# Two light seats, the second and the sixth, in place of three in an expert stage that streams its weights

## The chip, the cores and the metric

The kernel runs on one core of one Trainium2 chip. The metric is the device time of one execution in microseconds (us), as the median of several runs. Lower is better. Engines are named as the profile names them: PE is TensorE (PEld its weight loads), DVE is VectorE, ACT is ScalarE, POOL is GpSimd, and SP issues the transfers.

## The reference, cut to what matters

The program is a two-layer backbone over 256 latent tokens of width 1024. The first layer has attention, a pooling mixer and a dense SwiGLU. The second has Fourier mixing and then a mixture of eight experts, of which each token uses two:

```python
logits = (h @ router_w).astype(jnp.float32)
top_v, top_i = lax.top_k(logits, TOP_K)                 # TOP_K = 2, N_EXPERTS = 8
top_p = jax.nn.softmax(top_v, axis=-1)
...
for e in range(N_EXPERTS):
    y = y + gates[..., e:e + 1] * swiglu(h, w1[e], w3[e], w2[e])
```

All is float32. One expert has three matrices of 1024 x 3584 elements. With the inputs given, the eight experts, from the first to the last, are chosen by 45, 81, 70, 57, 48, 58, 78 and 75 tokens.

## The kernel before

**Seats and slots.** The experts are run one after the other in eight *seats*. Each seat takes the weights of one expert and the tokens that chose it, gathered into *slots* in groups of 32 (`QUAD`). A heavy seat has `CAP = 96` slots, which are three groups. A light seat has `LIGHT_CAP = 64`, which are two. `LIGHT_PLACES = (1, 3, 7)` makes the second, fourth and eighth seat light. The seats are counted from 0 here as in the code: seats 1, 3 and 7. Expert 0 always gets order 0, and the others are ordered by falling load (orders 1 to 7 for 81, 78, 75, 70, 58, 57 and 48 tokens). `SEAT_ORDER` says which order sits in which seat: before, seats 1, 3 and 7 hold the experts with 58, 57 and 48 tokens. An expert with more tokens than its seat has slots would need a further round over all eight experts; with these loads there is one round.

Seats 0 to 3 are unrolled. Seats 4 to 7 are the body of a loop that runs once per further group of four seats, here once; which of its four seats is light is said by `LIGHT_IN_LOOP`. Ahead of seats 0 and 4, `gather` (L2264 on PE) picks the tokens of the next four seats into `x_group`.

**The steps of a seat.** The weights of an expert are cut into 42 pieces of 1 MB. A seat works through twelve steps: `up(0,0)`, `up(0,1)`, `down(3)` of the seat before, `up(1,0)`, `up(1,1)`, `down(0)`, `up(2,0)`, `up(2,1)`, `down(1)`, `up(3,0)`, `up(3,1)`, `down(2)`. Their step numbers are 0 to 11. Steps 2, 9 and 10 have two pieces, all others four. Between `up(1,0)` and `up(1,1)` PE *combines* the output of the seat before into the residual (L2274, 16 matmuls). `up` (L2294) waits until all pieces of its step have landed. `down` (L2307) waits piece by piece. The number of their matmuls goes with the groups of slots:

```python
for k in range(4):
    for g in range(slots_of(light)):       # 3 groups, or 2 in a light seat
        ...
        for c in range(4):
            last = mm(bank[g][c * QUAD:(c + 1) * QUAD, 0:count * P], ...)
...
for m, (j, n, g, c, opens) in enumerate(DOWN_LIGHT if light else DOWN):   # 8 or 12 matmuls per piece
```

So an `up` of four pieces is 48 * 2 = 96 rows in the trace when heavy (the weights are float32, and each matmul of the source shows as two instructions) and 64 when light.

**The order of the loads.** SP issues the pieces in the order of the steps. They land in 16 places of the buffer `ring`, four for each step modulo four. A step's load is issued only when the step four before it is done, as its pieces take the same places. This is the wait at L594:

```python
for step, (q, count) in STEP_PIECES.items():
    sp.wait_ge(e_used, STEPS * i + (step - FOURS))     # FOURS = 4
    for at in range(count):
        load(step, before if step == STEP_LAST else e, at, q + at)
```

Once per seat a table of 256 KB is loaded too. ACT (L1002) and DVE (L1658, L1662) turn the sums of an `up` into the hidden values that `down` reads. After seat 7 there is a last `down(3)`, a combine and the final norm.

Of the kernel before, what the change touches and what calls it, by code (L numbers as in the profile page):

```python
# [40 lines left out]
TRIPLES = CAP // QUAD  # L41
GROUP = 4
LIGHT_CAP = 64
LIGHT_PLACES = (1, 3, 7)
LIGHT_IN_LOOP = (3,)
SEAT_ORDER = (0, 5, 1, 6, 2, 3, 4, 7)
MAX_ROUNDS = 3
TABLE = EXPERTS * (MAX_ROUNDS + 1)

# [91 lines left out]
def constants():  # L141
# [3 lines left out]
    def put(name, a):  # L145
        con[:a.shape[0], CON[name][0]:CON[name][1]] = a
# [16 lines left out]
    for place in range(EXPERTS):  # L163
        opening = LIGHT_CAP if place in LIGHT_PLACES else CAP
        later = LIGHT_CAP if place % GROUP in LIGHT_IN_LOOP else CAP
        first[1:, place] += opening + later * np.arange(MAX_ROUNDS)
    assert all((first[-1] - 1)[place] >= min(T, 2 * T // max(order, 1)) for place, order in enumerate(SEAT_ORDER))
    put("first_slot", np.tile(first.reshape(1, -1), (P, 1)))
    put("tie", np.tile(np.concatenate([[float(P * T)], -np.arange(1.0, EXPERTS)]), (P, 1)))
    put("seat_order", np.tile(np.array(SEAT_ORDER, np.float32), (P, 1)))  # L170
    put("eps", np.full((P, 1), EPS))
# [41 lines left out]
def build(nc, vec_d, con_d, rope_d, x_d, ctx_d, ada_d, mixa_d, mixb_d, attn_d, mixout_d, ffn_d,  # L213
          dft_d, fnet_d, router_d, moe_d, out_d):
    ctx = ExitStack()
    with ctx:
# [520 lines left out]
        def _(act):  # L737
# [249 lines left out]
            def take_y(i, step):  # L987

                act.wait_ge(e_used, STEPS * i + step)
                act.wait_ge(spread_taken, i)  # L990
                for n in range(2):
                    nc.scalar.activation(y_parts[0][:, n * 512:(n + 1) * 512], bank[3 + n][:, :], ACT.Copy,  # L992
                                         scale=slot_gate[:, n:n + 1]).then_inc(y_high[n], 1)
# [10 lines left out]
            def expert(i, first, light):  # L1004

                gates(i, 0, first, light)
                if not first:
                    take_y(i, STEP_LAST)
                gates(i, 1, first, light)
                gates(i, 2, first, light)  # L1010
                gates(i, 3, first, light)
# [4 lines left out]
            for j in range(GROUP):  # L1016
                expert(j, j == 0, j in LIGHT_PLACES)
            act.wait_ge(loops_ready, 1)
            groups = act.value_load(loops[0:1, 0:1], min_val=EXPERTS // GROUP, max_val=EXPERTS // GROUP * MAX_ROUNDS)
            with nc.Fori(1, groups, engines=bass.OrderedEngineSet([act.engine]), hint_back_edge=True) as group:  # L1020
                take_gathered(group)
                for j in range(GROUP):
                    expert(GROUP * group + j, False, j in LIGHT_IN_LOOP)
            take_y(GROUP * groups, 0)
# [7 lines left out]
        def _(dve):  # L1032
# [580 lines left out]
            def group_picks(group):  # L1613

                spots = [P, GROUP, CAP]
                for t in range(2):
                    ins = nc.vector.tensor_tensor(pick_group[:, t, :].rearrange("p (a b) -> p a b", a=GROUP),
                                                  C("slot_of")[:, P:P + CAP].unsqueeze(1).to_broadcast(spots),
                                                  rank_at[:, t, bass.ds(GROUP * group, GROUP)].unsqueeze(2).to_broadcast(spots),
                                                  ALU.is_equal)  # L1620
                ins.then_inc(group_picked, 1)
# [42 lines left out]
            def expert(i, first, light):  # L1664

                hidden(i, 0, light)
                if first:
                    take_tables()
                else:
                    take_y(i)  # L1670
                    for pair in range(4):
                        dve.wait_ge(part_ready[pair], i)
                        add_part(pair)
                    take_spread(i, light)
                hidden(i, 1, light)
                hidden(i, 2, light)
                if first:
                    take_spread(i, light)
                hidden(i, 3, light)
# [4 lines left out]
            for j in range(GROUP):  # L1684
                expert(j, j == 0, j in LIGHT_PLACES)
            groups = dve.value_load(loops[0:1, 0:1], min_val=EXPERTS // GROUP, max_val=EXPERTS // GROUP * MAX_ROUNDS)
            group_picks(1)
            with nc.Fori(1, groups, engines=bass.OrderedEngineSet([dve.engine]), hint_back_edge=True) as group:
                take_gathered(group)
                for j in range(GROUP):  # L1690
                    expert(GROUP * group + j, False, j in LIGHT_IN_LOOP)
                group_picks(group + 1)
# [14 lines left out]
        def _(pe):  # L1707
# [591 lines left out]
            def down(phase, turned, i, step, light):  # L2299

                pe.wait_ge(e_turned, turned)
                for at in range(2 if phase == 3 else 4):
                    landed_wait(i, step, at)
                    source = landed(step, at).rearrange("p (j n) -> p j n", j=2)
                    for m, (j, n, g, c, opens) in enumerate(DOWN_LIGHT if light else DOWN):
                        blk = 2 * at + j
                        last = mm(bank[3 + n][c * QUAD:(c + 1) * QUAD, :],  # L2307
                                  hiddenT[phase % 2][:, g, blk * QUAD:(blk + 1) * QUAD],
                                  source[:, j, n * 512:(n + 1) * 512],
                                  start=(phase == 0 and at == 0 and opens),  # L2310
                                  stop=(phase == 3 and at == 1 and (light or m in DOWN_ENDS)), skip_group_check=True)
                last.then_inc(e_used, 1)
# [6 lines left out]
            def expert(i, j, first, group, light, light_before):  # L2319

                if j == 0:
                    pe.wait_ge(x_first, KD // 2 * group + 2)
                    pe.wait_ge(x_second, KD // 2 * group + 2)
                up(i, j, 0, 0, first, light)
                if j == 0:
                    pe.wait_ge(x_first, KD // 2 * (group + 1))
                    pe.wait_ge(x_second, KD // 2 * (group + 1))
                up(i, j, 0, 1, first, light)
                if not first:
                    down(3, PHASES * TRIPLES * i, i, STEP_LAST, light_before)  # L2330
                up(i, j, 1, 0, first, light)
                if first:
                    turn_tables()
                else:
                    pe.wait_ge(part_added[3], i)
                    for pair in range(4):
                        combine(i, pair)
                up(i, j, 1, 1, first, light)
                pe.wait_ge(part_added[3], i + 1)
                if first:  # L2340
                    pe.wait_ge(tables_taken, 1)
                down(0, PHASES * TRIPLES * i + 3, i, STEP_OF["down", 0], light)
                up(i, j, 2, 0, first, light)
                up(i, j, 2, 1, first, light)
                down(1, PHASES * TRIPLES * i + 6, i, STEP_OF["down", 1], light)
                up(i, j, 3, 0, first, light)
                up(i, j, 3, 1, first, light)
                down(2, PHASES * TRIPLES * i + 9, i, STEP_OF["down", 2], light)
# [3 lines left out]
            for j in range(GROUP):  # L2352
                expert(j, j, j == 0, 0, j in LIGHT_PLACES, j - 1 in LIGHT_PLACES)
            pe.wait_ge(loops_ready, 1)
            groups = pe.value_load(loops[0:1, 0:1], min_val=EXPERTS // GROUP, max_val=EXPERTS // GROUP * MAX_ROUNDS)
            with nc.Fori(1, groups, engines=bass.OrderedEngineSet([pe.engine]), hint_back_edge=True) as group:
                pe.wait_ge(part_added[3], GROUP * group)
                gather(group)
                for j in range(GROUP):
                    expert(GROUP * group + j, j, False, group, j in LIGHT_IN_LOOP, (j - 1) % GROUP in LIGHT_IN_LOOP)  # L2360
            turns = GROUP * groups
            down(3, PHASES * TRIPLES * turns, turns, 0, GROUP - 1 in LIGHT_IN_LOOP)
            for pair in range(4):
# [71 lines left out]
```

## Time and profile before

| what | value |
|---|---|
| median of 3 runs | 1260.18 us (1259.77 to 1260.21) |
| the profiled execution, its own time | 1262.11 us |
| its span in the trace | 1260.3 us |
| PE busy | 1190.3 us (94%), of it 524.7 us L2294 and 260.1 us L2307 |
| PEld busy | 633.6 us (50%) |
| DVE / ACT busy | 429.4 us (34%) / 222.9 us (18%) |
| bytes moved | 459.58 MB, 365 GB/s over the span |
| loads of expert pieces | 336 of 1024 KB |
| mean granted clock of PE | 0.985 |

The span is what the trace covers; the run's own time is 1.81 us longer. Busy shares are averages over stages with different limits. The expert stage begins at about 392 us, with the first gather.

### The profile page before, as it was taken

To read this page: it belongs to the slowest core of one execution; us is meant where nothing else is said; L and a number is where in the kernel's file an instruction comes from. 1 tells how busy PE (TensorE), PEld (TensorE's weight loads), DVE (VectorE), ACT (ScalarE), POOL (GpSimd) and SP (SyncE) were. 2 spreads that over 40 slices of the span, in tenths; PEclk is the share of its full clock that TensorE was granted. 3 is DMA by queue.
4 is the path that set the end of the run, shared out by engine and by line. 5 is a ranking of instruction groups with operands and counts; after the bars stand their busy time and mean duration, and the time that the engine had idled before them with its cause. 6 is when DMAs were issued, how large, how long until landed. Compare 5 with 4: busy or idle time off the path is not lost.

```text
span 1260.3 us, 25948 instructions
## 1 busy us (share of the span) xinstructions
PE 1190.3 (94%) x11365; PEld 633.6 (50%) x11365; DVE 429.4 (34%) x853; ACT 222.9 (18%) x375; POOL 16.8 (1%) x34
## 2 busy tenths in 40 slices
PE   8999999999999999987899987899999999999796
PEld 6757999999995334323233432423333343333233
DVE  4588799999765001200120020112002001200203
ACT  4375534333443000000000000000000000000002
POOL 0400000000000000000000000000000000000000
PEclk9999999999999999989899998999999999999999
DMA  9963798988754889999999999999999999999994
GB/s 391 355 242 107 283 394 337 373 332 344 273 198 173 354 325 401 414 420 421 419 420 419 410 421 421 420 419 421 395 419 420 392 401 416 421 370 410 421 421 193
DMA packets 60828, 459.58 MB, mean 365 GB/s; under 512 B 6960, under 2 KB 7344, under 8 KB 9392
## 3 DMA queue, kind: packets, MB, share of 16 engines
q1 hardware_dynamic: 60720, 457.95, 89.4%
q8 instruction: 91, 1.49, 0.5%
q14 instruction: 17, 0.14, 0.0%
HBM read 456.81 MB, written 1.11 MB: 363 GB/s over the span
## 4 chain that ended last, share of the span: by engine, by line
PE 61%; DMA 17%; DVE 14%; SPq 4%; issue 3%; ACT 1%; DVEq 0%; ACTq 0%
PE bank L2294 31%; DMA ring<-in_moe 15%; PE bank L2307 15%; DVE work L1109 6%; DVE split L1093 4%; PE bank L1834 4%; SPq L594 4%; DMA ring<-in_ada 2%; PE bank L1906 1%; PE bank L1726 1%; PE bank L2274 1%; SPq L638 1%; DVE ring L1383 1%; DVE split L1394 1%; PE bank L2042 1%
## 5 line engine op out<-in xcount | busy, mean ns | idle before, releaser
L2294 PE MATMUL bank<-ring,work 128*32 128x512 f32 (+1 forms) x5376 | 524.7, 548 | 47.1 <-DMA ring<-in_moe 44.2
L2294 PEld LDWEIGHTS bank<-ring,work 128*32 128x32 f32 x5376 | 180.7, 111 | 384.1 <-issue 357.8
L2307 PE MATMUL bank<-ring,moe 128*32 128x512 f32 x2352 | 260.1, 592 | 4.0 <-DMA ring<-in_moe 4.0
L1658 DVE TENSOR_TENSOR moe<-moe,bank 128x256 f32<-128x256 f32 (+1 forms) x84 | 28.1, 384 | 624.4 <-ACT moe L1002 624.4
L2307 PEld LDWEIGHTS bank<-ring,moe 128*32 128x32 f32 x2352 | 78.3, 110 | 176.6 <-issue 162.3
L1002 ACT ACTIVATE moe<-bank 128x256 f32<-128x256 f32 (+1 forms) x84 | 24.4, 357 | 757.9 <-PE bank L2294 757.9
L2127 PE MATMUL bank<-split 128*128 128x256 f32 x1024 | 125.4, 283 | 0.8 <-DVE split L1093 0.7
L2127 PEld LDWEIGHTS bank<-split 128*128 128x128 f32 x1024 | 123.7, 192 | 1.6 <-DVE split L1093 1.2
L1093 DVE TENSOR_TENSOR split<-ring,split 128x2048 fp32r<-128x2048 f32 x33 | 75.5, 2289 | 7.3 <-ACT split L910 3.2
L1109 DVE SCALAR_TENSOR_TENSOR work<-ring,condp,work 128x512 f32<-128x512 f32 x98 | 73.6, 751 | 4.1
L910 ACT ACTIVATE split<-ring 128x2048 fp32r<-128x2048 f32 x31 | 59.3, 1914 | 74.9 <-PE bank L2127 72.6
L2117 PE MATMUL bank<-split 128*128 128x256 f32 x480 | 59.4, 283 | 0.0
L2117 PEld LDWEIGHTS bank<-split 128*128 128x128 f32 x480 | 58.3, 192 | 0.4 <-issue 0.4
L1834 PE MATMUL bank<-split 128*128 128x256 f32 x384 | 47.5, 284 | 0.0
L1644 DVE SCALAR_TENSOR_TENSOR xT<-bank,ada,xT 128x256 f32<-128x256 f32 x64 | 25.9, 476 | 62.9 <-PE bank L2274 62.9
L1834 PEld LDWEIGHTS bank<-split 128*128 128x128 f32 x384 | 46.4, 192 | 1.4 <-issue 1.4
L1048 DVE TENSOR_TENSOR split<-ring,split 128x1024 fp32r<-128x1024 f32 (+1 forms) x24 | 27.8, 1174 | 7.5 <-ACT split L755 7.2
L755 ACT ACTIVATE split<-ring 128x1024 fp32r<-128x1024 f32 (+1 forms) x24 | 24.0, 1017 | 32.9 <-PE bank L1834 18.2
L1662 DVE STREAM_TRANSPOSE moe<-moe 128x256 f32<-128x256 f32 (+1 forms) x84 | 28.2, 382 | 0.0
L1906 PE MATMUL bank<-split 128*128 128x256 f32 x168 | 25.8, 305 | 1.1 <-ACT split L784 0.9
L1906 PEld LDWEIGHTS bank<-split 128*128 128x128 f32 x168 | 21.6, 190 | 4.0 <-issue 3.5
L1636 DVE SCALAR_TENSOR_TENSOR split<-bank,small,split 128x512 fp32r<-128x512 f32 x16 | 11.3, 746 | 34.0 <-ACT split L992 34.0
(277 smaller groups left out, 617.4 us busy)
## 6 DMA issues: line engine op xcount, KB each, us to landing
ring<-in_moe SPq DMA_DIRECT2D x336, 1024.0 KB, 18.2
ring<-in_ffn SPq DMA_DIRECT2D x16, 2048.0 KB, 8.0
ring<-in_ada SPq DMA_DIRECT2D x28, 1024.0 KB, 7.0
ring<-in_ada SPq DMA_DIRECT2D x10, 2048.0 KB, 10.6
ring<-in_mixout SPq DMA_DIRECT2D x2, 2048.0 KB, 9.3
ring<-in_fnet SPq DMA_DIRECT2D x2, 2048.0 KB, 8.9
ring<-in_mixa SPq DMA_DIRECT2D x2, 1024.0 KB, 15.2
tail<-tables SPq DMA_DIRECT2D x8, 256.0 KB, 18.2
```

Source lines behind the costliest of these rows:

```text
L594: sp.dma_start(landed(step, at), moe_d[e, q]).then_inc(piece_in[step % FOURS][at], 16)
L910: nc.scalar.activation(high_d[:, q % SPLITS_DENSE, :], piece_view(q), ACT.Copy).then_inc(high_ready, 1)
L1093: nc.vector.tensor_tensor(low_d[:, q % SPLITS_DENSE, :], piece_view(q), plain(high_d[:, q % SPLITS_DENSE, :]), ALU.subtract).then_inc(low_ ...
L1109: ins = nc.vector.scalar_tensor_tensor(out=total, in0=half_view(h)[:, k, :], scalar=weight, in1=total, op0=ALU.mult, op1=ALU.add)
L1658: nc.vector.tensor_tensor(gate_e[:, g, 0:n], gate_e[:, g, 0:n], bank[g][:, n:2 * n], ALU.mult).then_inc(e_hidden, counts_for(light, g))
L1662: nc.vector.transpose(hiddenT[phase % 2][:, g, 0:n], gate_e[:, g, 0:n]).then_inc(e_turned, counts_for(light, g))
L1834: last = mm(bank[banks[c // 2]][:, (c % 2) * T:(c % 2) * T + T], parts[left][:, k, j * P:(j + 1) * P], source[right][:, k0 + k, :], start= ...
L1906: last = mm(out, parts[left][:, k, lo:hi], h_in[right][:, k0 + k, 0:n], start=((left, right) == PRODUCTS[0] and k0 + k == 0 and opens), st ...
L2117: last = mm(bank[FFN_BANKS[k // 2]][:, (k % 2) * T:(k % 2) * T + T], w[:, j, k * P:(k + 1) * P], hidden_parts[g % 2][:, right, j, :], star ...
L2127: last = mm(bank[kind == "w3"][:, j * T:(j + 1) * T], w[:, k, j * P:(j + 1) * P], h_parts[:, right, k, :], start=(n == 0 and j == 0 and k ...
L2294: last = mm(bank[g][c * QUAD:(c + 1) * QUAD, 0:count * P], x_group[:, 4 * half + k, j * CAP + g * QUAD:j * CAP + (g + 1) * QUAD], source[: ...
L2307: last = mm(bank[3 + n][c * QUAD:(c + 1) * QUAD, :], hiddenT[phase % 2][:, g, blk * QUAD:(blk + 1) * QUAD], source[:, j, n * 512:(n + 1) * ...
```

## The change

Seat 1 stays light, seats 3 and 7 become heavy, and seat 5 becomes light. The three constants that say this change, and nothing else does:

```diff
-LIGHT_PLACES = (1, 3, 7)
-LIGHT_IN_LOOP = (3,)
-SEAT_ORDER = (0, 5, 1, 6, 2, 3, 4, 7)
+LIGHT_PLACES = (1, 5)
+LIGHT_IN_LOOP = (1,)
+SEAT_ORDER = (0, 6, 1, 2, 3, 7, 4, 5)
```

In seats 0 to 7 the groups of slots were 3, 2, 3, 2, 3, 3, 3, 2 (21 in all) and are now 3, 2, 3, 3, 3, 2, 3, 3 (22). The light seats 1 and 5 hold the experts with 57 and 48 tokens. The expert with 58 tokens sits in seat 7, with 96 slots. The bytes that are loaded and the order of the steps stay as they were. The tables that tell slots from tokens (`first_slot`) are made from the same constants.

## Rows read from the trace of the kernel before

**Rows 1.** The page, section 2: 40 slices of 31.5 us each.

```profile
PE   8999999999999999987899987899999999999796
...
DMA  9963798988754889999999999999999999999994
GB/s 391 355 242 107 283 394 337 373 332 344 273 198 173 354 325 401 414 420 421 419 420 419 410 421 421 420 419 421 395 419 420 392 401 416 421 370 410 421 421 193
```

**Rows 2.** Busy time by stretch: us, PE, PEld, DVE, ACT, POOL, clock, DMA share, GB/s.

```profile
602.00:715.00 113.00, 112.07 (x1120) 38.72 (x1123) 13.50 (x40) 4.69 (x14) 0.00 (x0) 0.98 1.01 418
715.00:802.00 87.00, 75.15 (x725) 26.96 (x720) 12.10 (x34) 3.69 (x10) 0.00 (x0) 0.94 1.01 419
...
842.00:953.00 111.00, 111.00 (x1128) 38.06 (x1132) 12.09 (x38) 3.79 (x13) 0.00 (x0) 1.00 1.00 413
953.00:1063.00 110.00, 110.00 (x1120) 37.62 (x1116) 13.50 (x40) 4.33 (x14) 0.00 (x0) 1.00 0.99 406
1063.00:1168.00 105.00, 103.67 (x1063) 35.49 (x1056) 13.48 (x39) 5.67 (x15) 0.00 (x0) 1.00 0.98 402
1168.00:1248.00 80.00, 66.66 (x635) 24.68 (x636) 12.04 (x34) 4.56 (x11) 0.00 (x0) 0.96 0.92 382
```

**Rows 3.** Timeline of PE, seats 2 to 4: start, us, what, idle before.

```profile
601.87 22.66 PE L2294 MATMUL bank<-ring,work 128*32 128x512 f32 x192 [8.27 <-DMA ring<-in_moe]
...
639.34 2.18 PE L2274 MATMUL bank<-split 128*128 128x256 f32 x16
...
713.63 13.92 PE L2294 MATMUL bank<-ring,work 128*32 128x512 f32 x128
...
735.92 8.47 PE L2294 MATMUL bank<-ring,work 128*32 128x512 f32 x64 [3.22 <-DMA ring<-in_moe]
...
765.72 8.93 PE L2294 MATMUL bank<-ring,work 128*32 128x512 f32 x64 [5.35 <-DMA ring<-in_moe]
775.65 7.08 PE L2294 MATMUL bank<-ring,work 128*32 128x512 f32 x64 [1.00 <-DMA ring<-in_moe]
...
805.36 1.92 PE L2307 MATMUL bank<-ring,moe 128*32 128x512 f32 x16 [0.56 <-DMA ring<-in_moe]
807.21 6.08 PE L2264 MATMUL bank<-split 128*128 128x384 f32 x32
815.49 20.81 PE L2294 MATMUL bank<-ring,work 128*32 128x512 f32 x192 [2.19 <-DMA ring<-in_moe]
...
841.90 10.51 PE L2294 MATMUL bank<-ring,work 128*32 128x512 f32 x96 [2.18 <-DMA ring<-in_moe]
852.34 2.18 PE L2274 MATMUL bank<-split 128*128 128x256 f32 x16
```

**Rows 4.** Timeline of PE, seats 5 and 6.

```profile
962.80 2.17 PE L2274 MATMUL bank<-split 128*128 128x256 f32 x16
...
1037.08 20.78 PE L2294 MATMUL bank<-ring,work 128*32 128x512 f32 x192
1057.68 5.33 PE L2307 MATMUL bank<-ring,moe 128*32 128x512 f32 x48
...
1073.24 2.17 PE L2274 MATMUL bank<-split 128*128 128x256 f32 x16
```

**Rows 5.** Timeline of PE, seat 7 and the last matmuls of the stage.

```profile
1147.53 13.92 PE L2294 MATMUL bank<-ring,work 128*32 128x512 f32 x128
...
1197.74 9.66 PE L2294 MATMUL bank<-ring,work 128*32 128x512 f32 x64 [6.01 <-DMA ring<-in_moe]
...
1238.21 1.92 PE L2307 MATMUL bank<-ring,moe 128*32 128x512 f32 x16 [0.56 <-DMA ring<-in_moe]
...
1243.13 1.92 PE L2307 MATMUL bank<-ring,moe 128*32 128x512 f32 x16 [0.51 <-DMA ring<-in_moe]
```

**Rows 6.** The chain that ended last, where the stage begins: start, us, what.

```profile
392.53 5.07 PE bank L2264 x26
397.60 20.78 PE bank L2294 x192
```

## The prediction

> **What bounds the kernel now.** I read first the slices of the page, then the busy time by seat, then PE's timeline seat by seat. In the slices [rows 1] the first third is a mixture of stages that the change doesn't touch. From the sixteenth slice on, both PE and the transfers look full: PE shows 9 nearly everywhere and the transfers stand at about 420 GB/s. Averages can't say which of the two sets the end, so I went by seat.
>
> A seat must bring in 42 pieces of 1 MB, 44.04 MB, and a small table. In seats 2 and 3 the transfers run without a pause at 418 and 419 GB/s [rows 2]. One seat's worth at this pace is read off two waits for the same step: step 3 of seat 3 starts when its last piece has landed, at 735.92, and step 3 of seat 4 at 841.90 [rows 3]. That is **106.0 us of transfers per seat**, heavy or light.
>
> PE's own pace is read where it never waits. The combine of seat 5 starts at 962.80 and that of seat 6 at 1073.24 [rows 4], with PE busy in the whole of the stretch [rows 2]: **110.44 us per heavy seat**. Of these, 2.1 us are the combine. The rest goes with the groups of slots: two heavy `up`s take 20.78 us for 192 instructions, two light ones 13.92 us for 128, and both are 0.108 to 0.109 us each [rows 4, 5]. So one group is worth (110.44 - 2.1)/3 = **36.1 us** of PE, and a light seat would need 74.3 us.
>
> So a heavy seat is bound by PE (110.4 against 106.0), and a light one by transfers (106.0 against 74.3). A light seat in the trace shows it: in seat 3, PE waits 3.22 and 5.35 us before single `up`s [rows 3], and in seat 7, 6.01 us [rows 5]. The last seat is light, and so the kernel ends on transfers: the last pieces are eaten as they land, one matmul group of 1.92 us for each, up to 1243.13 [rows 5].
>
> What links the two is the ring. While PE is the slower one, SP waits for places, and the transfers slacken: 413, 406 and 402 GB/s in seats 4, 5 and 6 [rows 2], against 419. They can be only so far ahead, and what they could have brought beyond this is lost for good.
>
> **The change part by part.** Seats 0, 1 and 2 keep their forms, so all stays as it is up to the combine of seat 2 at 639.34 [rows 3]. From here I follow PE.
>
> 1. Seat 3 is now heavy. From combine to combine it takes a heavy seat's 110.44 us, if the pieces are there. They are: the one at issue is step 3, which lands at 735.9 [rows 3] and isn't needed before 639.34 + 110.44 - 10.4 = 739.4; the next, step 6, lands at 765.7 and is needed one combine and two steps of 10.3 us behind the combine's start, at 772.5. Combine of seat 3: 749.78.
>
> 2. Seat 4 is heavy as before, but now PE comes to it late, with the pieces waiting. Before, the gather of 6.08 us [rows 3] lay inside the time in which PE would have waited for the first pieces of seat 4 anyway (it still waited 2.19 us behind it, up to 815.49). That cover is gone, and the gather is paid in full. Its price is 6.08 us from its row. The other bound is 8.3 us, if the 2.19 us behind it were really a wait for the copies into `x_group`; the row names the transfers, and behind the opening gather the `up` follows at once, at 397.60 [rows 6], so I take 6.08. Combine of seat 4: 749.78 + 110.44 + 6.08 = 866.30.
>
> 3. From a combine to the start of the next seat's step 0 is 1037.08 - 962.80 = 74.28 us [rows 4]. Seat 5 starts at 940.58. It is now light and comes after three heavy seats, as seat 7 did before, with the ring as full as the waits at L594 let it be. From the start of seat 7 to its last piece of step 11 was 1238.21 - 1147.53 = 90.68 us [rows 5]. I take this for seat 5. The other light seat, seat 3, with an emptier ring, took 805.36 - 713.63 = 91.73 us [rows 3], which gives the upper bound. Last piece of seat 5: 1031.26.
>
> 4. Seat 6 has to wait for its four first pieces. Behind seat 3 this was 815.49 - 805.36 = 10.13 us [rows 3]. Start of seat 6: 1041.39. From there to the combine is 639.34 - 601.87 = 37.47 us as in seat 2, or 852.34 - 815.49 = 36.85 as in seat 4 [rows 3]. Seat 2 had the longer wait in front of it, as seat 6 will, since there is no gather to fill it: 37.47. Combine of seat 6: 1078.86.
>
> 5. Seat 7 is heavy: combine at 1078.86 + 110.44 = 1189.30, end of its step 11 at + 74.28 = 1263.58. The last `down(3)` has three groups, 5.33 us [rows 4]: the last matmul ends at 1268.91. Before, it ended at 1243.13 + 1.92 = 1245.05 [rows 5]. What comes after it (copy, combine, norm, store) is the same, 15.2 us.
>
> The sum is 1268.91 - 1245.05 = **+23.9 us**. On the span of 1260.3 this is 1284.2, on the profiled execution's own 1262.11 it is 1286.0, and on the median of the runs shown, which lies 1.9 us lower, 1260.18 + 23.9 = **1284.1 us**.
>
> Against the 36.1 us of PE that one more group takes, 12.2 us stay hidden, in waits that PE no longer has. What is left comes from where the light seats sit: behind the last of them PE now has two heavy seats to do at its own pace.
>
> Other engines: ACT and DVE work on three groups in place of two in one more seat, but they are busy 4 to 14 us of a heavy seat's 110 [rows 2], behind PE's sums and ahead of its next step. That costs nothing; no heavy seat of before shows a wait of PE for them. The bytes are the same, and with 57, 48 and 58 tokens in seats of 64, 64 and 96 slots no further round is run.
>
> PE's clock: in seats 4 and 5 it is 1.00 with PE never idle, in the stretches with light seats 0.94 to 0.98 [rows 2], since an `up` after a wait runs partly at the lower of its two levels (1.2 in place of 2.4 GHz): 9.66 us behind 6.01 us of idleness, 7.08 us otherwise [rows 3, 5]. One light seat fewer means fewer of these slow restarts, but they lay in time in which PE was ahead of the transfers, and those that remain are inside the stretches taken in parts 3 and 4. The Trainium skill (TensorE: Matmul & The Clock Gate, section HAM oscillation) says that a wait for transfers drops the clock and makes the next tile start cold, so that fewer waits would be a gain. By this rule alone the change would save the 2.58, 1.85 and 1.39 us that such restarts cost in seats 7 and 3; the trace agrees with the slow restart, but the time isn't on the path. The sum has no term for it.
>
> **The rivals.**
>
> *The transfers keep their lead (about 1270).* If they weren't held up in the heavy seats 3 and 4, the first pieces of seat 6 would land two saturated seats after those of seat 4, at 815.49 + 2 * 106.0 = 1027.5, not 1041.4. Then all that follows is 13.9 us earlier: 1270.2. For it: at 842 to 953, right behind a light seat, they still ran at 413 GB/s. Against it: 406 and 402 in the seats after, and a ring whose short steps 9 and 10 leave fewer pieces ahead. Between this and the forecast lie partial cases.
>
> *Nothing is to be seen (1260).* This is the one on the other side. The transfers set the end before, the bytes are the same, and the added PE work is hidden behind them. It is so if a heavy seat really needs less than 106.0 us of PE; that is the point from which it decides. The Trainium skill has a rule that speaks for it (Perfetto Trace Analysis, section Identifying the Most-Contended Engine): PE's busy share says little about its headroom, and one should look at the busy share of the weight loads. By this rule PE at 37.62 us of weight loads in 110 us would have ample room. Against it stands that two seats in a row take 110.4 us each without a wait, and that the time goes down with the number of instructions in the light ones.
>
> *PE loses its clock or gets into contention (above 1290).* PE would run from the combine of seat 2 to the start of seat 5, 301 us, without a pause, and again for the last 227 us. Before, it ran so from 841.90 to beyond 1147.53, at 1.00 [rows 2]. If it lost a twentieth of the last 227 us, it would be 11 us, 1295. Nothing in the profile speaks for it.
>
> **How the numbers follow.** The forecast has 0.86, a lead kept in full or mostly (below 1277) 0.06, beyond 1290 0.05, nothing to be seen or faster 0.03. The terms with two ends move the sum by -0.6 to +3.3 us (gather +2.2, light seat +1.1, restart -0.6). Below, I go half the way to the first rival, as the lead is the one quantity that I take over from another seat: 1277. Above, to 1290. Slower by over 0.2% (2.5 us, about what a measurement of this kernel can tell from no change) has 0.97, within it 0.02, faster 0.01.
>
> **What would show it.** Right: PE's timeline is the same up to the combine of seat 2. The combines of seats 3, 4, 6 and 7 start near 749.8, 866.3, 1078.9 and 1189.3. The gather is followed by an `up` without a wait. Seats 3 and 4 and seats 6 and 7 show no wait for `ring<-in_moe` behind step 3, and the last `down`s come without waits, with transfers done some 15 to 20 us before the end. GB/s falls under 410 in seats 3, 4 and 7. It would be wrong if PE waited for pieces in seats 3 or 7, if seat 6 started well before 1041, or if heavy seats took other than 110.4 us.

## The result, and the profile after

The changed kernel takes **1283.80 us** (median of 4 runs, 1283.16 to 1284.83), the kernel before 1260.12 us in the same comparison: 23.7 us more, a ratio of 1.0189 (95% interval 1.0172 to 1.0207). The prediction was 1284.1 us.

First the page of the changed kernel. These are the lines that answer to [rows 1], now with slices of 32.1 us, and the two costliest groups of PE.

```profile
span 1283.0 us, 26684 instructions
...
PE   8999999999999999976999999999997979999997
...
DMA  9963798898555879999999999999799999999981
GB/s 393 353 235 117 286 392 339 344 362 326 222 231 222 356 318 404 421 420 421 420 421 418 417 421 384 403 407 416 306 411 422 419 420 420 421 410 419 421 354 35
...
L2294 PE MATMUL bank<-ring,work 128*32 128x512 f32 (+1 forms) x5632 | 545.9, 545 | 39.6 <-DMA ring<-in_moe 37.1
...
L2307 PE MATMUL bank<-ring,moe 128*32 128x512 f32 x2464 | 271.0, 592 | 2.2 <-DMA ring<-in_moe 2.2
```

There are 256 more matmuls at L2294 and 112 more at L2307, one group of slots. What matters is the end of the lines: before, the transfers ran full up to the last slice but one (421, then 193 GB/s); now they fall to 354 and 35 GB/s in the last two slices while PE stays at 9 and then 7 (before, the last slice of PE had a 6). In the middle they dip to 306.

PE's timeline of the changed kernel (start, us, instructions, idle before with what ended it) answers to [rows 3 to 5]:

```profile
602.54 22.99 PE L2294 MATMUL bank<-ring,work 128*32 128x512 f32 x192 [8.24 <-DMA ring<-in_moe]
...
639.20 2.17 PE L2274 MATMUL bank<-split 128*128 128x256 f32 x16
...
749.65 2.17 PE L2274 MATMUL bank<-split 128*128 128x256 f32 x16
...
824.04 6.07 PE L2264 MATMUL bank<-split 128*128 128x384 f32 x32
830.04 20.81 PE L2294 MATMUL bank<-ring,work 128*32 128x512 f32 x192
...
866.23 2.17 PE L2274 MATMUL bank<-split 128*128 128x256 f32 x16
...
940.52 13.92 PE L2294 MATMUL bank<-ring,work 128*32 128x512 f32 x128
...
990.60 16.91 PE L2294 MATMUL bank<-ring,work 128*32 128x512 f32 x128 [6.02 <-DMA ring<-in_moe]
...
1030.70 1.92 PE L2307 MATMUL bank<-ring,moe 128*32 128x512 f32 x16 [0.56 <-DMA ring<-in_moe]
1040.84 22.30 PE L2294 MATMUL bank<-ring,work 128*32 128x512 f32 x192 [8.22 <-DMA ring<-in_moe]
...
1077.64 2.17 PE L2274 MATMUL bank<-split 128*128 128x256 f32 x16
...
1188.09 2.17 PE L2274 MATMUL bank<-split 128*128 128x256 f32 x16
...
1252.07 15.63 PE L2307 MATMUL bank<-ring,moe 128*32 128x512 f32 x144
1269.30 1.70 PE L2274 MATMUL bank<-split 128*128 128x256 f32 x12 [1.59 <-DVE split L1636]
```

Read it by the combines (the rows of L2274). That of seat 2 stands at 639.20, as before (639.34). Seats 3 and 4 then follow without a wait: 749.65 and 866.23. The gather of 6.07 us has an `up` right behind it, at 830.04; before, there was a wait of 2.19 us for pieces in that place [rows 3]. The light seat 5 waits for pieces down to its last one at 1030.70, and seat 6 for its first ones, 8.22 us. From 1079.74 on no PE row of the stage has a wait for pieces; the one wait left, 1.59 us for DVE ahead of the last combine, stands in the kernel before as well. The last row of `down`s is one block of 144 instructions, where the kernel before took its last pieces one at a time, as they landed [rows 5]. The last matmul of the stage ends at 1252.07 + 15.63 = 1267.70, against 1245.05.

The busy time by stretch of the changed kernel (us, PE, PEld, DVE, ACT, POOL, clock, DMA share, GB/s), to be read beside [rows 2]. The first two run from the combine of seat 2 to that of seat 4, the third is the rest of seat 4, the fourth the light seat 5, and the last one runs from the combine of seat 6 to that of seat 7.

```profile
640.00:750.00 110.00, 110.00 (x1119) 37.30 (x1118) 13.48 (x40) 4.69 (x14) 0.00 (x0) 1.00 1.01 419
750.00:866.00 116.00, 116.00 (x1152) 42.74 (x1150) 17.00 (x46) 7.01 (x18) 0.00 (x0) 1.00 0.98 402
866.00:941.00 75.00, 75.00 (x796) 27.14 (x796) 10.00 (x32) 2.49 (x9) 0.00 (x0) 1.00 0.90 370
941.00:1041.00 100.00, 80.19 (x772) 28.28 (x768) 11.23 (x32) 3.69 (x10) 0.00 (x0) 0.95 1.01 417
...
1079.00:1189.00 110.00, 110.00 (x1118) 37.30 (x1118) 13.05 (x40) 4.69 (x14) 0.00 (x0) 1.00 1.01 417
```

The combine lies inside a seat, between its fourth and its fifth step, so these stretches are no seats. Cut by seats, the heavy seats 3, 4, 6 and 7 (the last one up to the end of its transfers) read:

```profile
713.00:824.00 111.00, 111.00 (x1128) 37.74 (x1120) 14.52 (x42) 4.69 (x14) 0.00 (x0) 1.00 0.99 408
830.00:941.00 111.00, 111.00 (x1129) 37.95 (x1132) 14.12 (x41) 4.72 (x15) 0.00 (x0) 1.00 0.94 383
1041.00:1152.00 111.00, 110.37 (x1108) 37.05 (x1108) 13.51 (x40) 4.69 (x14) 0.00 (x0) 0.99 1.01 418
1152.00:1249.00 97.00, 97.00 (x972) 32.73 (x968) 12.21 (x34) 4.08 (x11) 0.00 (x0) 1.00 0.98 403
```

The lead of the transfers is lost in seats 3 and 4: PE is busy all the time, and the transfers slacken to 408 and 383 GB/s. SP's waits from 866 to 941 us, by releaser (total, times, longest), are all for steps of PE, 65.3 us of 75:

```profile
SPq L594 <- PE bank L2294: 41.6, 6, 10.4
SPq L594 <- PE bank L2307: 23.7, 3, 9.2
```

SP also waits at L594 where the transfers run full (81.7 us of the 110 from 640 to 750), so its waits alone don't show a full ring. Together with the fall in GB/s they speak for it, and the runs with late loads below test it.

### The profile page after: what moved, and what is told of

Its sections match the earlier page's. It is cut to its first block, busy times and chain, and to the rows that moved or that the text cites. A ratio compares the mean times of both kernels' runs of the same rounds, so it can differ in the third digit from the quotient of the medians.

```text
span 1283.0 us, 26684 instructions
## 1 busy us (share of the span) xinstructions
PE 1223.5 (95%) x11733; PEld 643.6 (50%) x11733; DVE 431.7 (34%) x861; ACT 224.3 (17%) x379; POOL 17.2 (1%) x34
## 4 chain that ended last, share of the span: by engine, by line
PE 68%; DVE 13%; DMA 12%; SPq 3%; issue 2%; ACT 1%; DVEq 0%; ACTq 0%
PE bank L2294 35%; PE bank L2307 17%; DMA ring<-in_moe 11%; DVE work L1109 6%; DVE split L1093 4%; PE bank L1834 4%; SPq L594 3%; PE bank L1906 2%; PE bank L1726 1%; PE bank L2274 1%; PE bank L2264 1%; DVE ring L1383 1%; DVE split L1394 1%; PE bank L2042 1%; DVE work L1107 0%
## 5 line engine op out<-in xcount | busy, mean ns | idle before, releaser
L2294 PE MATMUL bank<-ring,work 128*32 128x512 f32 (+1 forms) x5632 | 545.9, 545 | 39.6 <-DMA ring<-in_moe 37.1
L2294 PEld LDWEIGHTS bank<-ring,work 128*32 128x32 f32 x5632 | 186.2, 111 | 391.7 <-issue 363.1
L2307 PE MATMUL bank<-ring,moe 128*32 128x512 f32 x2464 | 271.0, 592 | 2.2 <-DMA ring<-in_moe 2.2
L2307 PEld LDWEIGHTS bank<-ring,moe 128*32 128x32 f32 x2464 | 81.7, 110 | 182.2 <-issue 174.3
```

Source lines behind the costliest of these rows:

```text
L2294: last = mm(bank[g][c * QUAD:(c + 1) * QUAD, 0:count * P], x_group[:, 4 * half + k, j * CAP + g * QUAD:j * CAP + (g + 1) * QUAD], source[: ...
L2307: last = mm(bank[3 + n][c * QUAD:(c + 1) * QUAD, :], hiddenT[phase % 2][:, g, blk * QUAD:(blk + 1) * QUAD], source[:, j, n * 512:(n + 1) * ...
```

## The experiments

The theory: the stage is a race between PE (110.4 us per heavy seat) and the transfers (106.0 us per seat), tied together by a ring of four steps, and what sets the end is the longest path through both. The rivals: only the number of groups counts; the transfers set the time wherever PE waits; the loss comes from the gather alone, or from something within PE.

**Where the light seats sit.** Four other arrangements were run, each an edit of the three constants.

*Light seats 1 and 7* (22 groups):

```diff
-LIGHT_PLACES = (1, 5)
-LIGHT_IN_LOOP = (1,)
-SEAT_ORDER = (0, 6, 1, 2, 3, 7, 4, 5)
+LIGHT_PLACES = (1, 7)
+LIGHT_IN_LOOP = (3,)
+SEAT_ORDER = (0, 6, 1, 3, 2, 4, 5, 7)
```

> Light seats 1 and 7, 22 groups of slots as in the changed kernel, the second light seat last. Theory (PE's pace behind the last light seat decides; the place matters): PE as in the changed kernel up to the combine of seat 4 at 866.3, then two heavy seats, start of seat 7 at 866.3 + 110.44 + 110.44 + 74.28 = 1161.5, its last piece of step 11 90.68 us later, end of the last matmul at 1259.0, which is 13.9 us behind the kernel before: 1274 us. Rival (only the number of groups matters): as the changed kernel, 1283.8 us.

Measured: 1272.63 us, ratio to the kernel before 1.0100 (1.0083 to 1.0117). *Light seats 1, 3 and 5* (21 groups, `LIGHT_PLACES = (1, 3, 5)`, `LIGHT_IN_LOOP = (1,)`, `SEAT_ORDER = (0, 5, 1, 6, 2, 7, 3, 4)`):

> Light seats 1, 3 and 5: 21 groups of slots as before, but the last light seat is the sixth. Theory: as before up to the combine of seat 4 at 852.3, start of seat 5 at 926.6, last piece of step 11 at 1017.3, seat 6 at 1027.4, its combine at 1064.9, that of seat 7 at 1175.3, last matmul ends at 1254.9: 9.9 us behind the kernel before, 1270 us. Rival (only the number of groups matters): 1260.1 us, no change.

Measured: 1272.43 us, ratio 1.0092 (1.0076 to 1.0109).

Both change a small part of the computation. In seat 4, PE picks the form of the `down(3)` of seat 3 by `(j - 1) % GROUP in LIGHT_IN_LOOP`, and this fits only when seats 3 and 7 have the same form. So the first leaves out seat 3's third group in that step, and the second adds a third group that isn't seat 3's. Both were run again with the form taken from the seat itself:

```diff
-    expert(GROUP * group + j, j, False, group, j in LIGHT_IN_LOOP, (j - 1) % GROUP in LIGHT_IN_LOOP)
+    expert(GROUP * group + j, j, False, group, j in LIGHT_IN_LOOP, (j - 1 if j else GROUP - 1) in (LIGHT_IN_LOOP if j else LIGHT_PLACES))
```

> Light seats 1 and 7 again. In the first run of this arrangement the down(3) that runs in seat 4 had the light form though the seat before it was heavy, so a third of seat 3's last block (16 rows, 1.7 us of PE) was left out of the output; here it has the heavy form. Theory: the 1.7 us are on PE's path between two heavy seats, so the time goes up by 1.7 us to 1274.3 us, as worked out for that run, 1274. Rival (the step is covered): 1272.6 us as there.

> Light seats 1, 3 and 5 again. In the first run of this arrangement the down(3) that runs in seat 4 had the heavy form behind the light seat 3, so it added a third group of slots that holds nothing of that seat; here it has the light form. Theory: seat 4 waits for its step 3 behind it in any case, so the 1.7 us are covered: 1.1 us of them at most can be seen, 1271.3 to 1272.4 us. Rival: 1270.7 us, the whole 1.7 less.

Measured: 1274.05 us (ratio 1.0106, 1.0089 to 1.0123) and 1271.65 us (1.0092, 1.0074 to 1.0110). The sizes are those of the theory, though steps of 1 to 2 us are no larger than these intervals.

*Light seats 3 and 7* (22 groups, `LIGHT_PLACES = (3, 7)`, `LIGHT_IN_LOOP = (3,)`, `SEAT_ORDER = (0, 1, 2, 6, 3, 4, 5, 7)`):

> Light seats 3 and 7, 22 groups. Theory: seats 1 and 2 at PE's pace, start of seat 3 at 723.2, its last piece of step 11 at 813.8, the gather behind it covered by the wait for the pieces of seat 4, combine of seat 4 at 860.8 against 852.3 before, and from there all as before: 8.5 us, 1268.6 us. That is 5.4 us less than with light seats 1 and 7, of which the gather's cover is 6.1. Rival (only the number of groups matters): 1283.8 us.

Measured: 1268.35 us, ratio 1.0060 (1.0043 to 1.0076).

*Light seats 0, 3, 5 and 7* (20 groups, `LIGHT_PLACES = (0, 3, 5, 7)`, `LIGHT_IN_LOOP = (1, 3)`, `SEAT_ORDER = (0, 3, 1, 5, 2, 6, 4, 7)`):

> Four light seats, 0, 3, 5 and 7: 20 groups; seat 0 holds expert 0 with 45 tokens. Theory: seat 0 frees its places faster and the transfers, held up in it before, run full from about 405 us; start of seat 4 near 799 (before 815.5), of seat 6 near 1011, of seat 7 near 1123, last matmul ends near 1220.6: 24 us less than before, 1236 us, bound by transfers nearly throughout. Rival (the kernel before is bound by transfers already, and more light seats can't help): 1260 us. Rival (only the number of groups matters, 36.1 us of PE each and 23.7 of it seen): 1236 as well, so that this run tells only the first rival apart.

Measured: 1241.49 us, ratio 0.9851 (0.9835 to 0.9867). This beats both kernels. All of them together:

| light seats | groups | expected, us | measured, us |
|---|---|---|---|
| 1, 3, 7 (before) | 21 | | 1260.1 |
| 1, 5 (the change) | 22 | 1284.1 | 1283.8 |
| 1, 7 | 22 | 1274 | 1274.1 |
| 3, 7 | 22 | 1268.6 | 1268.4 |
| 1, 3, 5 | 21 | 1270 | 1271.7 |
| 0, 3, 5, 7 | 20 | 1236 | 1241.5 |

The expected times are those of the first run of each arrangement, the measured ones of 1, 7 and 1, 3, 5 those with the forms taken from the seat. Three arrangements with the same 22 groups and the same bytes differ by 15.4 us, and two with 21 groups by 11.5 us. That the number of groups alone counts is ruled out. Moving the last light seat from the sixth place to the eighth gives 9.7 us back (1283.8 to 1274.1). Moving the first one from seat 1 to seat 3 gives 5.7 more (to 1268.4): behind seat 3 the gather falls into a wait for pieces again, and the 6.1 us of the gather are about what is gained. PE's rows there, with light seats 3 and 7:

```profile
813.87 6.07 PE L2264 MATMUL bank<-split 128*128 128x384 f32 x32
822.14 20.81 PE L2294 MATMUL bank<-ring,work 128*32 128x512 f32 x192 [2.20 <-DMA ring<-in_moe]
```

The four light seats came out 5 us slower than expected, but much faster than before. Their PE rows show both ends of the gain:

```profile
396.16 13.94 PE L2294 MATMUL bank<-ring,work 128*32 128x512 f32 x128
...
458.43 3.66 PE L2294 MATMUL bank<-ring,work 128*32 128x256 f32 x64 [2.02 <-DMA ring<-in_moe]
...
478.38 22.23 PE L2294 MATMUL bank<-ring,work 128*32 128x512 f32 x192 [8.20 <-DMA ring<-in_moe]
...
799.73 10.51 PE L2294 MATMUL bank<-ring,work 128*32 128x512 f32 x96 [2.21 <-DMA ring<-in_moe]
...
1221.42 1.92 PE L2307 MATMUL bank<-ring,moe 128*32 128x512 f32 x16 [0.53 <-DMA ring<-in_moe]
```

Seat 0 is so fast that it waits for pieces before it ends. Seat 4 starts at 799.73, not 815.49, as expected (near 799). Ahead of seat 4 both kernels have the same ten groups and two light seats, only in other places (0 and 3, not 1 and 3): these 15.8 us are gained by moving one light seat to the start, with no group fewer. The last piece is taken at 1221.42, 21.7 us before that of [rows 5], so the stage ends at 1223.3 where 1220.6 was expected. That is 2.7 us of the miss. The other 2.7 us lie between profile and runs: the profiled executions are 1262.11 - 1240.42 = 21.7 us apart, the medians 19.0, as the profiled one of before was 1.6 us above its median and this one 1.1 us below.

**No waits for pieces: what a group costs in itself.** In both kernels only the first half of most pieces was loaded. PE's instructions are unchanged.

```diff
-    sp.dma_start(landed(step, at), moe_d[e, q]).then_inc(piece_in[step % FOURS][at], 16)
+    cols = PIECE // 2 if piece_slot(step, at) < 14 else PIECE
+    sp.dma_start(landed(step, at)[:, 0:cols], moe_d[e, q][:, 0:cols]).then_inc(piece_in[step % FOURS][at], 16)
```

> The kernel before, with only the first half of each piece loaded (but for the pieces in the last two places of the ring, which are loaded whole), so that the output isn't the reference's; PE's work is unchanged. Theory: a seat's transfers are 23 MB and take under 60 us, under the 74.3 us of a light seat, and PE never waits. The expert stage then takes PE's own time: 502.3 + 3 * 74.3 + 4 * 110.44 + 6.1 + 5.2 = 1178 for the last matmul in place of 1245, so 1193 us. Rival (PE's rows hide a bound of their own other than waits for pieces): well above 1193.

> The changed kernel, with the same half loads, so that the output isn't the reference's. Theory: without waits for pieces nothing hides a group of slots, and the difference to the kernel before with half loads is one full group, 36.1 us: 1229 us. Rival (a group of slots costs 23.7 us by itself, by some overlap within PE or with DVE and ACT): 1217 us.

Measured: 1195.52 and 1230.20 us, 34.7 us apart (expected were 1193 and 1229, 36.1 apart). The last matmul of the first ends at 1178.0 us in its trace, as worked out. The busy time of one stretch of the first of the two, nearly the whole stage:

```profile
500.00:1170.00 670.00, 670.00 (x6764) 233.35 (x6760) 92.11 (x264) 32.15 (x90) 0.00 (x0) 1.00 0.70 248
```

PE is busy in 670.00 of 670 us at full clock. In their traces seat 1 begins at 501.62 and 500.70, and the spans are 1193.3 and 1228.4: so the stage from there on is 35.1 + 0.9 = 36.0 us longer, one group of 36.1. The whole group shows when nothing can hide it, and of the 23.7 us with full loads none comes from a saving inside PE. It also sizes what waits for pieces, with the slow restarts behind them, cost: 65 us in the kernel before (1260.8 - 1195.5), 54 us in the changed one (1283.8 - 1230.2). The 11 to 12 us between these two are the part of the group that stays hidden.

This run also settles the rival that went by PE's share of weight loads. PE never waits here, and PEld is busy 233.35 us of 670, 35%. The Trainium skill (Perfetto Trace Analysis, section Identifying the Most-Contended Engine) has one judge TensorE's headroom by the busy share of weight loads and by the work done against peak, not by matmul busy time. A low share of weight loads did not mean here that more work would fit without time; for these streams of 32-column weights the trace bears out the busy time and the instruction count.

**The gather.** The second gather was cut to one of its four products in both kernels:

```diff
                             for t in range(2):
+                                if not isinstance(group, int) and (n == 0 or t == 0):
+                                    continue
```

> The kernel before, where the second gather does one of its four products (8 matmuls in place of 32), so that the output isn't the reference's. Theory: the gather lies in the time in which PE waits for the first pieces of seat 4, so nothing changes, 1260.1 us. Rival (the gather is on the path in both kernels): 3.5 to 4.5 us less.

> The changed kernel, where the second gather does one of its four products, so that the output isn't the reference's. Theory: the cover of the gather is gone, PE comes to seat 4 with the pieces landed, and 24 matmuls less save 3.5 to 4.5 us, 1279.3 to 1280.3 us. Rival (the gather is covered here too, and the 23.7 us come from elsewhere): 1283.8 us.

Measured: 1261.43 us against 1260.81 for the kernel before in the same comparison (ratio 1.0004, 0.9994 to 1.0014), and 1281.35 us for the changed one with the short gather (1.0161, 1.0144 to 1.0178), 2.4 us under its 1283.80. The first is as the theory has it: free. Its trace shows the cover. The gather is shorter, and the wait behind it grows from 2.19 to 5.39 us, so that seat 4 starts at 816.02, against 815.49 before:

```profile
816.02 22.96 PE L2296 MATMUL bank<-ring,work 128*32 128x512 f32 x192 [5.39 <-DMA ring<-in_moe]
```

The second goes the right way but is smaller than expected. Taken each against the kernel before in its own comparison, the difference is 3.1 us (20.5 against 23.7), and as the two intervals touch (1.0178 and 1.0172), the times alone don't size it. PE's rows of the changed kernel with the short gather say why it is small:

```profile
822.43 0.80 PE L2266 MATMUL bank<-split 128*128 128x384 f32 x3
823.55 0.92 PE L2266 MATMUL bank<-split 128*128 128x384 f32 x3 [0.32 <-ACT work L984]
824.70 0.62 PE L2266 MATMUL bank<-split 128*128 128x384 f32 x2 [0.24 <-DVE work L1628]
825.43 20.81 PE L2296 MATMUL bank<-ring,work 128*32 128x512 f32 x192
```

With 8 matmuls the gather takes 825.43 - 822.43 = 3.00 us in place of 830.04 - 824.04 = 6.00. It now waits for ACT and DVE, which copy the banks out, so a quarter of the work is half of the time. It is on the path, as the `up` starts right behind it, without a wait for pieces.

**The depth of the ring.** The remaining rival was that the transfers keep their lead. SP was made to wait for one step more before it issues a load, in both kernels:

```diff
-    sp.wait_ge(e_used, STEPS * i + (step - FOURS))
+    sp.wait_ge(e_used, STEPS * i + (step - FOURS) + 1)
```

> The kernel before, where SP waits for one step more before it issues a step's loads, so that the transfers may be ahead of PE by three steps and not four. Bytes and PE's work are unchanged. Theory (PE's light seats eat the lead that the ring holds, and a full ring stops the transfers): behind heavy seats a light seat finds a lead that is one step, some 8 to 10 us, smaller, and waits that much more. Worked out step by step from 2.49 us per piece and 10.3 us per heavy step: about 30 us more, 1290 us. Rival (the transfers run at their own pace wherever PE waits, and the depth of the ring doesn't matter): 1260 us.

> The changed kernel with the same later issue of loads. Theory: two light seats in place of three pay for the smaller lead; worked out in the same way, about 25 us more than the changed kernel, 1308 us, and 18 us more than the kernel before with late loads. Rival (the depth of the ring doesn't matter): 1283.8 us. Rival (each seat pays alike): the same rise in both kernels.

Measured: 1295.64 us (ratio 1.0275, 1.0254 to 1.0295) and 1310.67 us (ratio 1.0394, 1.0366 to 1.0422; its two runs are 5 us apart). That is 34.9 us more than the kernel before, expected were 30, and 26.9 us more than the changed kernel, expected were 25. The bytes and PE's work are the same, so what PE loses is lead. Seat 7 of the kernel before with late loads, from its start:

```profile
1175.24 8.77 PE L2294 MATMUL bank<-ring,work 128*32 128x512 f32 x64 [3.36 <-DMA ring<-in_moe]
1185.08 7.07 PE L2294 MATMUL bank<-ring,work 128*32 128x512 f32 x64 [1.07 <-DMA ring<-in_moe]
...
1201.16 9.68 PE L2294 MATMUL bank<-ring,work 128*32 128x512 f32 x64 [3.86 <-DMA ring<-in_moe]
...
1276.91 1.92 PE L2307 MATMUL bank<-ring,moe 128*32 128x512 f32 x16 [1.89 <-DMA ring<-in_moe]
```

In [rows 5] seat 7 began with two `up`s in one row of 128 without a wait. Here each `up` of it waits. From the first `up` to the last matmul of the stage it is 1276.91 + 1.92 - 1175.24 = 103.6 us, against 1245.05 - 1147.53 = 97.5 before. The kernel with three light seats loses 8 us more than the one with two (34.9 against 26.9), so not each seat pays alike; with 5 us between the two runs of the second, only the direction of this is safe. The two are 15.0 us apart where 18 were expected. With three steps of lead heavy seats wait too: in the changed kernel seats 3 and 7 begin with waits for pieces of 3.28 and 3.38 us, where with four they have none. The reverse, a deeper ring, wasn't tried.

## Why the prediction was right, and where its steps were off

The forecast of 1284.1 us is 0.3 us from the median of 1283.8, and its path was the one seen. By its own steps:

| step | predicted, us | in the trace |
|---|---|---|
| combine of seat 3 | 749.8 | 749.65 |
| gather paid in full | 6.08 | 6.00 to the `up` behind it |
| combine of seat 4 | 866.3 | 866.23 |
| start of seat 5 | 940.6 | 940.52 |
| last piece of seat 5 | 1031.3 | 1030.70 |
| start of seat 6 | 1041.4 | 1040.84 |
| combine of seat 6 | 1078.9 | 1077.64 |
| combine of seat 7 | 1189.3 | 1188.09 |
| last matmul of the stage | 1268.9 | 1267.70 |

The difference of the two profiled spans is 22.7 us, that of the medians 23.7; the sum gave 23.9. So on the trace the sum is 1.2 us too long, and that the forecast lies within 0.3 us of the median is in part luck: the medians happen to be 1.0 us further apart than the two profiled executions.

Two terms make up the 1.2 us. The way from the start of the light seat 5 to its last piece, taken as 90.68 us from seat 7, measured 1030.70 - 940.52 = 90.18. The way from the start of seat 6 to its combine measured 1077.64 - 1040.84 = 36.80 us. I took seat 2's 37.47, since seat 2 also has a long wait ahead of it; the right one was seat 4's 36.85, which I had kept as the other bound. Here the next wait (0.63 us, for step 3) decides: step 3 starts 1067.20 - 1040.84 = 26.36 us behind the start of seat 6, and 841.90 - 815.49 = 26.41 us behind that of seat 4 before, though the first `up`s of the two took 22.30 and 20.81 us. So the landing of the pieces counts there, and not how slowly PE restarts.

The signs that I named held. The transfers fell under 410 GB/s in seats 3, 4 and 7 (408, 383 and 403), and further in seat 4 than I thought. The heavy seat right behind a light one still ran full (420 GB/s from 602 to 715 us, which is seat 2, and 418 in seat 6): a ring emptied by a light seat takes more than one heavy seat to fill, as at 110.4 against 106.0 us the transfers gain only 4.4 us per seat. "15 to 20 us before the end" is true of the end of the last matmul only: the transfers end at about 1250 us (they still move 354 GB/s from 1240 to 1250 and 8 GB/s after it), which is 18 us before the last matmul ends, but 33 us before the end of the span.

```profile
1240.00:1250.00 10.00, 10.00 (x176) 5.54 (x172) 0.00 (x0) 0.00 (x0) 0.00 (x0) 1.00 0.93 354
1250.00:1260.00 10.00, 10.00 (x120) 3.68 (x116) 2.20 (x8) 0.61 (x3) 0.00 (x0) 1.00 0.02 8
```

The rivals. *The transfers keep their lead* (1270) fails on the 370 GB/s with PE busy throughout, on the start of seat 6 at 1040.84 and not 1027.5, and on the runs with late loads, where one step less of lead moves the time by 27 and 35 us. *Nothing is to be seen* fails on the result, and the runs with half loads show that a group costs its whole 36 us once no wait hides it. *PE loses its clock*: it is 1.00 in all stretches in which PE is never idle. What the experiments add is that the 23.7 us depend on the place: dropping the light seat 3 alone costs 13.3 us (light seats 1 and 7, 1274.05 against 1260.78), and having the last light seat sixth and not eighth some 10 more (1283.8 against 1274.1).

## What to carry to other kernels

Where two resources take turns at being the slower one and a buffer links them, an average of each doesn't say what sets the end. Follow the slower one step by step, and keep in mind that the buffer caps what the other can save up. Put work that doesn't wait for the stream where the stream is being waited for, as the gather behind a light seat, which is free there and costs its 6.0 us elsewhere.

Where a light phase stands counts as much as how many there are. A light seat at the very end uses up the lead that the transfers gained in the heavy seats before it; with two heavy seats behind the last light one, these are paid in full at PE's pace (9.7 us more here). A light seat at the start lets the loads run full sooner: 391 GB/s from 397 to 514 us with seat 0 light, 318 from 397 to 502 us in the kernel before. The arrangement with it, 1241.5 us, is the best version here.

The Trainium skill (Perfetto Trace Analysis, section Optimization Strategy) says that a kernel with several regimes may gain from interleaving them. The runs with 22 groups agree only in part: light seats 3 and 7 stand as far apart as light seats 1 and 5, and the first arrangement takes 1268.4 us, the second 1283.8. So even mixing isn't enough; the place of the last light phase and of the gather count beside it.

## What the runs showed of the hardware that was not expected

In the changed kernel 192 instructions of `up` took 22.99 us behind a wait of 8.24 us (at 602.54), 22.30 us behind one of 8.22 (at 1040.84), and 20.78 us without a wait. The waits have the same length, and the restart costs 2.2 or 1.5 us. The granted clock goes with it: it is 0.50 at the start of both, and behind the costlier one it is still 0.50 from 605 to 607 us, where behind the other it is 0.77 from 1043 to 1045. A shorter wait, of 6.01 us, cost more in the kernel before: 9.66 us for 64 instructions in place of 7.08, 2.6 us [rows 5]. So the price of a slow restart can't be read off the length of the wait. In the runs with half loads, without waits, the clock stayed at 1.00 for 670 us of unbroken work.
